# A ring of weights cut by width, an opening norm that runs ahead of the modulation, and closing rows stored in halves

## The edit

The four buffers become one ring of 16,384 columns. Each group takes as many columns as it is wide, and a load waits for the groups that it overlaps. Groups of 4096 columns become two of 2048 (but for sv and the modulation). The weights lie in memory without gaps. The first norm and its sums stand ahead of the modulation in the order of TensorE and VectorE; the weight loads wait for the first tile of x, and the second tile of x waits for the first scaled rows. The final norm of the last but one item moves into the last merge. Each store of y leaves in two halves.

```diff
-NBUF = 4
+WRING, NW = 16384, 12
-KINDS = ([("sv", 0, 4096), ("q", 0, 4096), ("q", 1, 4096), ("kv", 0, 2048), ("pu", 0, 4096), ("su", 0, 4096)]
-         + [("gate", i, 3072) for i in range(8)] + [("wo", i, 4096) for i in range(4)] + [("wout", i, 4096) for i in range(2)]
-         + [("up", i, 4096) for i in range(11)] + [("down", i, 2816) for i in range(8)])
+KINDS = ([("sv", 0, 4096)] + [("q", i, 2048) for i in range(4)] + [("kv", 0, 2048)] + [("pu", i, 2048) for i in range(2)]
+         + [("su", i, 2048) for i in range(2)] + [("gate", i, 3072) for i in range(8)] + [("wo", i, 2048) for i in range(8)]
+         + [("wout", i, 2048) for i in range(4)] + [("up", i, 2048) for i in range(FT)] + [("down", i, 2816) for i in range(8)])
-    wl_d = din("wl", [2, len(KINDS), 128, 4096])
+    wl_d = din("wl", [2, WSIZE])
-    wbuf = [sb("wbuf%d" % i, [128, 4096], BF16) for i in range(NBUF)]
+    wring = sb("wring", [128, WRING], BF16)
+    wide = [4096 if key[0] == "ada" else WIDTH[key[1:]] for key in groups]
+    lies, takes, living, at = [], [], [], 0
+    for n, w in enumerate(wide):
+        at = 0 if at + w > WRING else at
+        takes.append([m for m in living if lies[m] < at + w and at < lies[m] + wide[m]])
+        living = [m for m in living if m not in takes[n]] + [n]
+        lies.append(at)
+        at += w
# TensorE: order at the start
+        norm(0, 1)
         for g in range(4):
             mod_group(0, g)
-        norm(0, 1)
# VectorE: order at the start
+        presum(0, 1, 0)
+        presum(0, 1, 1)
         for g in range(4):
             mod(0, g)
-        presum(0, 1, 0)
-        presum(0, 1, 1)
# VectorE: merge; the squares of the last but one item were in project(NI), ahead of scaled()
+                    if i == NI - 1:
+                        square_f(i - 1, dt_)
...
+            if i == NI - 1:
+                presum(i - 1, "f", 0)
+                presum(i - 1, "f", 1)
# GpSimd
-            key, o = groups[n], W[n % NBUF]
-            slot = wbuf[n % NBUF]
-            if n >= NBUF:
-                e.wait_ge(*used[n - NBUF])
-                if kept_here(n - NBUF):
-                    e.wait_ge(KEPT[n % NBUF], n - NBUF)
+            key, o, slot = groups[n], W[n % NW], wring[:, lies[n]:lies[n] + wide[n]]
+            for m in takes[n]:
+                e.wait_ge(*used[m])
+                if kept_here(m):
+                    e.wait_ge(KEPT[m % NW], m)
...
+        e.wait_ge(XIN[0], 0)
         for n in range(len(groups)):
             load(n)
-            if groups[n] == (0, "q", 0):
+            if groups[n] == (0, "pu", 0):
# SyncE: store_y, and the second load of x
-            e.wait_ge(FIN, (i, 7))
+            for ks in (slice(0, 4), slice(4, KT)):
+                e.wait_ge(FIN, (i, ks.stop - 1))
...
+        e.wait_ge(H, (0, 1, KT - 1))
         load_x(1)
```

More of the change, by code:

```diff
@@ L26 @@
 C_FNG, C_MASK, C_PINV, C_COND, NC = 2 * NS, 2 * NS + 8, 2 * NS + 9, 2 * NS + 73, 2 * NS + 89
-KINDS = ([("sv", 0, 4096), ("q", 0, 4096), ("q", 1, 4096), ("kv", 0, 2048), ("pu", 0, 4096), ("su", 0, 4096)]
-         + [("gate", i, 3072) for i in range(8)] + [("wo", i, 4096) for i in range(4)] + [("wout", i, 4096) for i in range(2)]
-         + [("up", i, 4096) for i in range(11)] + [("down", i, 2816) for i in range(8)])
+KINDS = ([("sv", 0, 4096)] + [("q", i, 2048) for i in range(4)] + [("kv", 0, 2048)] + [("pu", i, 2048) for i in range(2)]
+         + [("su", i, 2048) for i in range(2)] + [("gate", i, 3072) for i in range(8)] + [("wo", i, 2048) for i in range(8)]
+         + [("wout", i, 2048) for i in range(4)] + [("up", i, 2048) for i in range(FT)] + [("down", i, 2816) for i in range(8)])
 ROW = {k[:2]: n for n, k in enumerate(KINDS)}
 WIDTH = {k[:2]: k[2] for k in KINDS}
+WAT = [128 * sum(k[2] for k in KINDS[:n]) for n in range(len(KINDS))]
+WSIZE = 128 * sum(k[2] for k in KINDS)
 ITEMS = [(0, 0), (1, 0)]
@@ L361, in build_program @@
     lets = {}
-    W = [Sig("w%d" % i) for i in range(NBUF)]
+    W = [Sig("w%d" % i) for i in range(NW)]
     XIN = [Sig("x_in%d" % i) for i in range(4)]
-    KEPT = [Sig("kept%d" % i) for i in range(NBUF)]
+    KEPT = [Sig("kept%d" % i) for i in range(NW)]
     OUT, LD, LDS, LDG, LDC, SGW, SNGR, YOUT, STOUT = [Sig(n) for n in (
@@ L381, in evicted, with squared_f @@
         return ps.free[ps.bank[key]], key
+    def squared_f(i):
+        return G if i < NI - 2 else HT[0]
     groups = [("ada", 0, g) for g in range(4)]
@@ L392, in queue_in @@
     def queue_in(i):
-        for kind, n in (("q", 2), ("kv", 1), ("pu", 1), ("su", 1)):
+        for kind, n in (("q", 4), ("kv", 1), ("pu", 2), ("su", 2)):
             queue(i, kind, n)
@@ L402, in build_program @@
                 groups.append((i, "gate", 2 * m + d2))
-            groups.append((i, "wo", m))
+            for d2 in range(2):
+                groups.append((i, "wo", 2 * m + d2))
         if i + 1 < NI:
             queue(i + 1, "sv", 1)
-        queue(i, "wout", 2)
+        queue(i, "wout", 4)
         if i + 1 < NI:
             queue_in(i + 1)
-        queue(i, "up", 11)
+        queue(i, "up", FT)
         queue(i, "down", 8)
     place = {key: n for n, key in enumerate(groups)}
+    wide = [4096 if key[0] == "ada" else WIDTH[key[1:]] for key in groups]
[6 more added lines that the diff above has]
+        at += w
     used = {}
@@ L425, in group @@
             n = place[key]
-            e.wait_ge(W[n % NBUF], n)
-            return wbuf[n % NBUF][:, 0:WIDTH[key[1:]]].rearrange("p (k c) -> p k c", k=k)
+            e.wait_ge(W[n % NW], n)
+            return wring[:, lies[n]:lies[n] + wide[n]].rearrange("p (k c) -> p k c", k=k)
         def done(gkey, said):
@@ L434, in mod_group @@
             n = place[key]
-            e.wait_ge(W[n % NBUF], n)
-            wv = wbuf[n % NBUF][:].rearrange("p (k c) -> p k c", k=8)
+            e.wait_ge(W[n % NW], n)
+            wv = wring[:, lies[n]:lies[n] + 4096].rearrange("p (k c) -> p k c", k=8)
             pb, full = bank(key, b)
@@ L456, in norm @@
                 e.wait_ge(PRE, key)
-                src = G if w == "f" else HT[i % 2]
+                src = squared_f(i) if w == "f" else HT[i % 2]
                 for k in range(2):
@@ L492, in project @@
                 sample, nP = t == NTILES - 1, prompt_cols(j)
-                for gq in range(2):
+                for gq in range(4):
                     wv = group((j, "q", gq), 8)
-                    for f4 in range(4):
-                        said = proj(j, (j, "q", gq * 4 + f4), wv, f4 * 128, "mix", 1)
+                    for f2 in range(2):
+                        said = proj(j, (j, "q", gq * 2 + f2), wv, f2 * 128, "mix", 1)
                     done((j, "q", gq), said)
@@ L499, in project @@
                 norm(j - 1, 2)
-            if j >= NI and ITEMS[j - 2][1] == 1:
-                norm(j - 2, "f")
             if j < NI:
@@ L516, in project @@
                     norm(j - 2, "f")
[L517 to L524, removed]
+                for what, cols_of in (("pu", "in"), ("su", "mix")):
+                    for g2 in range(2):
+                        wv = group((j, what, g2), 8)
+                        for g4 in (2 * g2, 2 * g2 + 1):
+                            said = proj(j, (j, what, g4), wv, (g4 % 2) * 128, cols_of, 1)
+                        done((j, what, g2), said)
         def pool_map(j, gi, b=None):
@@ L563, in merge @@
                     e.wait_ge(*evicted((i, "t", len(steps(i)) - 1)))
[L564 to L567, removed]
                 for d2 in range(2):
                     dt_ = 2 * m + d2
+                    wb = group((i, "wo", dt_), 16)
+                    wa, wp, wg = wb[:, 0:8, :], wb[:, 8:12, :], wb[:, 12:16, :]
                     for what, wk, src, nk in (("oa", wa, yaT, 8), ("op", wp, dT, 4), ("og", wg, uuT, 4)):
@@ L572, in merge @@
                         for k in range(nk):
-                            ins = e.matmul(pb[:, cs], wk[:, k, d2 * 128:(d2 + 1) * 128], src[:, k, cs], k == 0, k == nk - 1)
+                            ins = e.matmul(pb[:, cs], wk[:, k, :], src[:, k, cs], k == 0, k == nk - 1)
                         ins.then_inc(full, (i, what, dt_))
-                done((i, "wo", m), (full, (i, "og", 2 * m + 1)))
+                    done((i, "wo", dt_), (full, (i, "og", dt_)))
             if i + 1 < NI:
                 gate_rows(i + 1)
-            for gq in range(2):
+            for gq in range(4):
                 wv = group((i, "wout", gq), 8)
-                for f4 in range(4):
-                    dt_ = gq * 4 + f4
+                for f2 in range(2):
+                    dt_ = gq * 2 + f2
                     pb, full = bank((i, "out", dt_))
@@ L584, in merge @@
                         e.wait_ge(M, (i, k))
-                        ins = e.matmul(pb[:, cs], wv[:, k, f4 * 128:(f4 + 1) * 128], qT[:, k, cs], k == 0, k == KT - 1)
+                        ins = e.matmul(pb[:, cs], wv[:, k, f2 * 128:(f2 + 1) * 128], qT[:, k, cs], k == 0, k == KT - 1)
```

(99 more changed lines are left out.)

## What the kernel has to compute

```python
mod = silu(c) @ w_ada + b_ada                      # sh1, sc1, g1, sh2, sc2, g2
h = rmsnorm(x, norm1_g) * (1 + sc1) + sh1
q, k, v, pu, su, sv, gates = split(h @ w_in)
ya = attn_prompt(q, k, v, sink)                    # 3 chunks of 64, sinks, distance bias
yb = pool_mixer(pu)                                # trailing means over 2, 4, 8, 16 rows
yc = spatial_gate(gelu(su), rmsnorm(gelu(sv)))
merged = sigmoid(ga) * (ya @ w_o_attn) + sigmoid(gb) * (yb @ w_o_pool) + sigmoid(gc) * (yc @ w_o_sgu)
x = x + g1 * (merged @ w_out)
h2 = rmsnorm(x, norm2_g) * (1 + sc2) + sh2
a, b = split(h2 @ ffn_w_up)
x = x + g2 * ((gelu(conv3(a)) * b) @ ffn_w_down)
# after both layers: y = rmsnorm(x, final_norm_g)
```

## Where the time went without the edit

| | before |
|---|---|
| median of 3 runs | 4541.02 us (4537.3 to 4541.54) |
| profiled execution, its time and its span | 4550.34 us, span 4548.8 us |
| TensorE / VectorE / ScalarE busy | 94% / 56% / 48% |
| TensorE waits for weights, for modulation weights, whole span | 56.9 us, 54.6 us |
| chain that ended last | TensorE 76%, DMA 11%, VectorE 3% |
| DMA share at 0-60, 60-120, 120-180, 180-240, 240-300, 300-400 us | 0.97, 1.02, 0.89, 1.02, 1.02, 0.97 |
| the same at 400-600, 600-1000, 1000-2000, 4000-4400 us | 0.94, 0.91, 0.92, 0.49 |
| TensorE busy at 0-60, 60-120, 120-180, 180-240 us | 3.97, 38.61, 36.83, 50.23 us |
| GB/s at 0-60 and 60-120 us | 192, 191 |

### Its profile

How to read it: one execution, slowest core, us unless ns; L and a number is a source line. 1 busy time by engine, 2 the same in 40 slices (tenths; PEclk the granted TensorE clock), 3 DMA queues, 4 the chain that set the end, 5 groups by cost and what they waited for, 6 DMA issues and landing times.

```text
span 4548.8 us, 72888 instructions; the slowest of 8 cores (4525.8 to 4548.8 us)
## 1 busy us (share of the span) xinstructions
PE 4270.4 (94%) x24118; PEld 2111.8 (46%) x24508; DVE 2529.0 (56%) x4860; ACT 2161.4 (48%) x4139; POOL 409.3 (9%) x777
## 2 busy tenths in 40 slices
PE   3689999988999999999999999999999999999996
PEld 2444444445444444444444444444444454444454
DVE  2454554635565556556564656555664647565746
ACT  2354444526363545545453635445453537354535
POOL 1000000000000000000000000000001010000010
PEclk9799999999999999999999999999999999999998
DMA  9999989999898879899899889787888689554555
GB/s 192 159 178 157 159 147 155 155 164 169 147 176 140 154 132 175 163 176 163 162 174 165 178 147 169 159 182 154 159 166 179 167 166 174 171 163 150 181 175 164
DMA packets 140139, 746.62 MB, mean 164 GB/s; under 512 B 17728, under 2 KB 30016, under 8 KB 83072
## 3 DMA queue, kind: packets, MB, share of 16 engines
q0 software_dynamic: 111568, 704.07, 80.9%
q1 hardware_dynamic: 28208, 37.85, 2.9%
HBM read 1211.77 MB, written 53.44 MB: 278 GB/s over the span
## 4 chain that ended last, share of the span: by engine, by line
PE 76%; DMA 11%; another core or an unknown queue 4%; DVE 3%; issue 3%; ACT 3%; DVEq 0%; ACTq 0%; SPq 0%; POOL 0%; POOLq 0%
PE ps L115 76%; DMA sb_wbuf<-wl 7%; DMA sb_wbuf<-wada 2%; DMA sb_x<-xT 1%; DVE sb_G L121 1%; ACT sb_ab L118 1%; ACT sb_hT L118 1%; DVE sb_acc L124 1%; DVE sb_x L124 1%; DMA wb<-sb_wbuf 1%; ACT sb_acc L118 0%; DVE sb_dT L124 0%; DVE sb_hT L121 0%; ACT L118 0%
## 5 line engine op out<-in xcount | busy, mean ns | idle before, releaser
L115 PE MATMUL ps<-sb_hT,sb_wbuf 128*128 128x512 bf16 (+3 forms) x12040 | 2502.9, 366 | 61.3 <-DMA sb_wbuf<-wl 34.3
L115 PEld LDWEIGHTS ps<-sb_hT,sb_wbuf 128*128 128x128 bf16 x12240 | 1198.8, 98 | 1341.2 <-issue 81.3
L115 PE MATMUL ps<-sb_G,sb_wbuf 128*128 128x512 bf16 (+3 forms) x3069 | 689.6, 370 | 17.6 <-DVE sb_G L121 6.1
L124 DVE SCALAR_TENSOR_TENSOR sb_ab<-sb_G,ps 128x512 f32<-128x512 bf16 (+3 forms) x432 | 276.2, 653 | 659.6 <-PE ps L115 604.1
L124 DVE SCALAR_TENSOR_TENSOR sb_acc<-sb_ab,sb_consts,sb_acc 128x512 f32<-128x512 f32 (+4 forms) x880 | 579.9, 660 | 48.7 <-DVE sb_acc L124 2.8
L139 POOL DMA_DIRECT2D sb_wbuf<-wl x544 | 287.6, 529 | 3089.9 <-PE ps L115 2890.9
L118 ACT ACTIVATE sb_ab<-ps 128x512 f32<-128x512 f32 (+5 forms) x724 | 480.3, 685 | 34.7 <-PE ps L115 34.1
L115 PEld LDWEIGHTS ps<-sb_G,sb_wbuf 128*128 128x128 bf16 x3168 | 299.9, 99 | 356.8 <-issue 82.3
L118 ACT ACTIVATE sb_hT<-sb_acc,sb_modT 128x512 bf16<-128x512 f32 (+3 forms) x320 | 194.4, 653 | 541.7 <-DVE sb_acc L124 539.8
L118 ACT ACTIVATE sb_G<-ps 128x512 bf16<-128x512 f32 (+7 forms) x512 | 266.4, 557 | 197.4 <-PE ps L115 185.5
L118 ACT ACTIVATE sb_acc<-sb_acc,sb_consts 128x512 f32<-128x512 f32 (+4 forms) x440 | 276.4, 637 | 91.3 <-DVE sb_acc L124 90.3
(11 more groups left out here) (106 smaller groups left out, 2971.2 us busy)
## 6 DMA issues: line engine op xcount, KB each, us to landing
sb_wbuf<-wl POOLq DMA_DIRECT2D x305, 1024.0 KB, 12.8
sb_wbuf<-wb POOLq DMA_DIRECT2D x91, 1024.0 KB, 6.7
sb_wbuf<-wl POOLq DMA_DIRECT2D x112, 768.0 KB, 8.6
sb_wbuf<-wl POOLq DMA_DIRECT2D x112, 704.0 KB, 9.0
sb_wbuf<-wada POOLq DMA_DIRECT2D x24, 1024.0 KB, 10.2
sb_wbuf<-wb POOLq DMA_DIRECT2D x32, 768.0 KB, 4.7
wb<-sb_wbuf POOLq DMA_DIRECT2D x22, 1024.0 KB, 12.6
sb_wbuf<-wb POOLq DMA_DIRECT2D x32, 704.0 KB, 4.8
```

The costliest lines, as they stand in the source:

```text
L115: return Ins(self.raw and self.raw.matmul(out, lhsT=l, rhs=r, start=start, stop=stop), self.lets)
L124: return Ins(self.raw and self.raw.scalar_tensor_tensor(**kw), self.lets)
```

## Measured

About level: a run takes 0.23% less time than it did.

| | before | after |
|---|---|---|
| median of all 22 runs | 4541.49 us | 4534.94 us |
| lowest of 22 runs | 4536.99 us | 4523.21 us |
| ratio of the undisturbed runs | 1 | 0.9977, 95% interval 0.9969 to 0.9985 |

The change makes the kernel 10.4 us faster (0.0023 of 4541.49 us; by the interval 7 to 14 us); 37 us had been forecast. In some executions the cores of one die show a lower granted clock and the time is longer, so the ratio is that of the runs without this (13 of the changed kernel, with a median of 4530.43 us), and the lines and means of the changed kernel come from the four cores of its profiled execution that were free of it.

The account below looks back on a forecast made before the run. TensorE, busy 94% of 4548.8 us, was taken to set the end, so only its 278 us of idle time could be won. Opening 8, middle 22, squares 6 and store 1 us made 37 us: 4504 us, range 4476 to 4532.

Parts of the forecast that it names:

- 22 us from the ring: Between 250 and 4400 us: half-size groups and no wasted slots cover over a third of TensorE's 61.5 us of waits.
- half of the opening's lead of 16 us kept: Opening: projections start near 53 us instead of 69.05 us, half of the 16 us is given back in item 0, 8 us kept.
- 7 us at the end: End: 6 us from the last but one item's squares leaving the chain, 1 us from storing in two halves.
- The strongest way to the other side: Layer 0: half-size transfers 0.5% longer, 2 to 3 us in each of nine items, and a worse opening: 4552 us; slower 0.07.

## Afterwards

### Why the prediction was right in direction and wrong in size

The main cause: most of the waits for weights that were to be won stand in stretches where the DMA engines are full, so that a finer ring finds no time in which a load could have run earlier. From 250 to 4400 us TensorE waited 61.3 us for weights before the change (a mean of the cores, as all waits and stages here for which no core is named). Of these 43.8 us stand in items 0 and 3 (an item is one tile in one layer), with a DMA share of 0.99 and 1.00 over the whole item. With 15 MB of modulation weights not loaded, and nothing else changed, item 0 ended 22 us sooner, and the kernel took 0.9888 of the time before, 40 us less than the changed kernel. That shows the bytes as the cause in item 0. Item 3 loads no modulation weights and kept 20.4 us of waits in that run; there the bytes are argued from the DMA share alone.

Another 11.2 us, in items 1 and 2, have a different cause. Nearly all of them are waits for modulation groups, which the change leaves at 4096 columns, and the DMA engines were not full ahead of them. One core of the changed kernel in item 1 (length, busy us of PE, PEld, DVE, ACT, POOL, granted clock, DMA share, GB/s; then a load that GpSimd issues and TensorE's work that needs it):

```profile
580.00:600.00 20.00, 20.00 (x94) 9.07 (x93) 12.31 (x24) 11.76 (x23) 2.12 (x4) 1.00 0.61 106
600.00:620.00 20.00, 20.00 (x95) 8.81 (x94) 12.79 (x24) 13.77 (x24) 2.11 (x4) 1.00 0.76 137
620.00:640.00 20.00, 17.05 (x159) 8.51 (x157) 10.17 (x21) 9.99 (x14) 1.59 (x3) 1.00 0.78 134
...
628.83 0.53 POOL L143 DMA_DIRECT2D sb_wring<-wada  x1 [11.49 <-PE ps L119]
...
639.98 0.94 PE L119 MATMUL ps<-sb_scT,sb_wring 128*128 128x2 bf16 x32 [2.95 <-DMA sb_wring<-wada]
```

GpSimd stood still for 11.5 us until TensorE had freed room, at a DMA share of 0.61 to 0.78, and the load came 2.95 us too late. So in these two items room was short, and the ring alone left their waits at 11.2 us; no run gave them more room, so this is read from the rows and not tested. Without the bytes these waits went too, and items 1 and 2 hold about half of that run's 40 us. But there a load of a modulation group took a median of 5.2 us from issue to landing instead of 9.8 us, which also ends a wait for room, so that run does not tell the two causes apart in these items.

- **The first step that failed: 22 us from the ring,** as half-size groups free space sooner and narrow groups waste none. Over a third of the waits was to go; with the ring alone a sixth went (51.5 us left of 61.3), and the kernel took 12 us less, with an interval of 2 to 22 us. The waits were read as a lack of depth. They were taken as one sum over 250 to 4400 us, but nearly nine tenths of it (on the profiled core 61.5 us less 2.7 us in items 4 to 13 and 5.1 us in item 14) stood before the end of item 3. A deeper buffer helps where transfers could have run earlier and were not allowed to. In items 0 and 3, with the engines full, there was no such time: over the whole of both TensorE waited 90.3 us before and 86.4 us with the ring alone. In items 1 and 2 there was, but the groups that it waited for were not among those that were cut. The Trainium skill, on its page "Perfetto Trace Analysis", section "DMA Optimizations", says that splitting transfers may help if the DMA engines are generally idle. The traces agree: in items 0 and 3, with full engines, the ring took 3.9 of 90.3 us; in item 14 a share of 0.91 ahead of the waits was idle enough for it to take them away.
- **What the ring does give:** 5 us in item 14, whose weights four buffers delivered with 5.1 us of waits and the ring with none (one core), and perhaps 3 to 5 us in items 4 to 13, where kernels with four buffers differ among themselves by as much (2491.7 to 2498.8 us).
- **The second step that failed: half of the opening's lead of 16 us kept.** The lead was there: the first large matmul starts 14.3 us sooner. But item 0 ends at 415.2 us, 5.2 us later than the mean of 410.0 us of three kernels with the old opening. With the new opening on the old buffers it ends at 406.3 us, so with that order about 4 us of the lead are kept, not 8. The other 9 us are lost to one line that the forecast passed over. The small tables (pool weights, cache, attention bias, identity) were issued after the first group of pu; halved groups put them between its halves. The second half came after a wait of 15.6 us, VectorE's pooling sums after it, attention 5 us late, and the DMA engines ran at a share of 0.64 and 114 GB/s from 120 to 140 us (wait and share on one core). GpSimd's work on that core shows why they ran low: it issued a modulation group at 104.26 us and could issue the next only when TensorE, in its late attention, had freed room:

```profile
125.90 0.53 POOL L143 DMA_DIRECT2D sb_wring<-wada  x1 [21.11 <-PE ps L119]
```

With the tables behind both halves that share is 1.01, item 0 ends at 406.4 us, and the kernel takes 0.9961 of the time before. (The forecast had also counted two further x tiles beside the first rows; on the profiled core the third tile was issued at 58.2 us, after the first had landed at 53.4 us.)
- **The step that held: 7 us at the end.** With the final norm and the stores moved alone, item 17 and the close take 152.9 us instead of 160.9 us: 6.2 us from the squares, for which 6 had been forecast, and 1.8 us behind the last x, for which 1 had. Not foreseen was that the earlier scaling of the final rows shortens a wait for VectorE in item 14 from 4.3 to 2.1 us (on one core). Alone that brings nothing, as the waits for weights there grow from 5.1 to 6.2 us; with the ring it adds about 2 us.
- **The strongest way to the other side did not come about:** half-size transfers were to lengthen every item of layer 0, and the only one that is longer with the ring is item 2, by 1.5 us (260.1 against 258.6 us with four buffers). Its price was also set too high: 0.5% of items of 228 to 411 us is 1 to 2 us each, not 2 to 3.

The parts by stage, against kernels that lack the part in question: item 0 +5.2 us, items 1 to 3 about +0.7, items 4 to 13 -5.0, item 14 -7.1, items 15 and 16 +0.9, item 17 and the close -7.1. The sum of -12 us lies within the measured 7 to 14 us. Against the forecast some 13 us are missing at the ring (22 forecast, 8 to 10 won) and 13 us at the opening (8 forecast, 5 lost), of which 9 us are the tables'.

### What to carry to other kernels

Before a wait for a transfer is counted as winnable by buffering, look at the DMA share of the stretch ahead of it. In the 100 us ahead of the waits for weights of the kernel before it was 0.99 and 0.98 in items 0 (from 120 us on) and 3, but 0.86, 0.89 and 0.90 in items 1, 2 and 14 (means weighted by the waits' length). Where it stays near 1, it is a matter of bytes, and only moving or reading fewer of them helps. Where it is below, it is one of room or order: see which group the issuing engine holds back, and whether the change touches that group. When groups are split, look for everything that is placed relative to a group, since "after this group" then means after half of it. A gain of one engine is only kept if the next wait behind it does not take it back, so two parts that are each worth little can be worth more together.

### What the runs showed of the hardware

In items 1 and 2 short waits of TensorE cost one and a half to two times their own length. In the stretch of item 1 behind the output projection the changed kernel's TensorE idled for 5.95 us, nearly all in three waits for weights, and soon after each of them its clock fell to 0.50, the lower level of 1.2 GHz, for a short while; the mean granted clock was 0.97. Without these waits the clock stayed at 1.00, the upper level of 2.4 GHz, and the same matmuls took 5.5 us less busy time on top. In item 2 it was 7.5 us of idle time and 3.5 us of busy time.

Two megabytes of x with rows of 2 KB took 13.7 us in an opening where no weights were loaded beside them and 51.9 us before, beside weight transfers with rows of 16 KB and, for most of that time, the next x tile. How fast x comes depends on the weight transfers beside it: 1.5 MB of x that are loaded from about 225 us on took 51.4 to 53.6 us beside weights in rows of 16 KB (all cores of the kernel before and of the one with the opening alone) and 33.4 to 36.3 us beside transfers of half the size, in rows of 8 KB (all cores with the ring alone). Halving the weight transfers cost no bandwidth over two stretches together: with the ring alone 176 GB/s at 180 to 240 us and 179 GB/s at 240 to 300 us, before 171 and 182 GB/s.
